# The first tap of a four-tap depthwise convolution moved from TensorE to VectorE and ScalarE

**Profile.** One profiled execution on the slowest core, in us unless ns is written; L12 is line 12 of the kernel. 1 busy time (PEld: TensorE's weight loads), 2 busy tenths in 40 slices (PEclk: granted clock), 3 DMA queues, 4 the chain that ended last, 5 costly groups with the idle time before them and its releaser, 6 DMA issues.

```text
span 2792.3 us, 66442 instructions; the slowest of 8 cores (2775.0 to 2792.3 us)
## 1 busy us (share of the span) xinstructions
PE 2697.6 (97%) x23628; PEld 1799.8 (64%) x23628; DVE 1221.5 (44%) x2277; ACT 1338.9 (48%) x3060; POOL 983.3 (35%) x1358
## 2 busy tenths in 40 slices
PE   5999999999989999999999999979999999999998
PEld 2445455555558887666666666646767677777775
DVE  2335667777765555555555555531111111111111
ACT  2555544454445555777777777742323222222221
POOL 3544555555531111222222222243333333333332
PEclk9999999999999999999999999989999999999999
DMA  9886777555436546577774444394111111111110
GB/s 168 186 180 161 151 153 148 134 125 130 112 78 117 92 96 122 95 141 137 148 133 115 91 99 95 100 224 132 47 50 47 50 47 50 47 50 47 51 47 35
DMA packets 417633, 295.26 MB, mean 106 GB/s; under 512 B 348960, under 2 KB 357408, under 8 KB 416800
## 3 DMA queue, kind: packets, MB, share of 16 engines
q1 hardware_dynamic: 400832, 238.54, 36.5%
q0 software_dynamic: 16480, 52.47, 11.1%
HBM read 183.10 MB, written 75.76 MB: 93 GB/s over the span
## 4 chain that ended last, share of the span: by engine, by line
PE 92%; DMA 3%; DVE 1%; ACT 1%; issue 1%; POOL 1%; SPq 0%; POOLq 0%; DVEq 0%; ACTq 0%
PE ps L754 23%; PE ps L1160 16%; PE ps L1141 15%; PE ps L893 13%; PE ps L1008 8%; PE ps L918 5%; PE ps L930 4%; PE ps L975 1%; DMA arena<-arena 1%; DMA arena<-w_scr 1%; DMA arena<-xin 1%; PE ps L807 1%; DMA arena<-hnT_scr 1%; PE ps L790 1%; PE ps L792 1%
## 5 line engine op out<-in xcount | busy, mean ns | idle before, releaser
L754 PE MATMUL ps<-arena 128*128 128x512 bf16 x3104 | 694.1, 382 | 37.8 <-DMA arena<-arena 28.1
L754 PEld LDWEIGHTS ps<-arena 128*128 128x128 bf16 x3104 | 299.6, 98 | 386.2 <-issue 48.3
L1141 PEld LDWEIGHTS ps<-arena 128*128 128x128 bf16 x8192 | 461.6, 98 | 8.6 <-issue 1.3
L720 POOL TENSOR_TENSOR arena<-arena 128x512 bf16<-128x512 bf16 x256 | 278.4, 1088 | 532.0 <-ACT arena L1432 532.0
L1141 PE MATMUL ps<-arena 128*128 128x128 bf16 x8192 | 464.1, 219 | 1.0 <-DVE arena L1793 1.0
L1160 PE MATMUL ps<-arena 128*128 128x512 bf16 x2048 | 447.2, 379 | 2.2 <-DMA arena<-w_scr 2.2
L893 PE MATMUL ps<-arena 128*128 128x256 bf16 (+1 forms) x3712 | 442.8, 273 | 5.4 <-DMA arena<-hnT_scr 5.2
L1432 ACT ACTIVATE arena<-ps 128x512 bf16<-128x512 f32 x256 | 151.9, 594 | 611.0 <-PE ps L1141 528.2
L893 PEld LDWEIGHTS ps<-arena 128*128 128x128 bf16 x3712 | 360.6, 99 | 50.0 <-issue 6.6
L1160 PEld LDWEIGHTS ps<-arena 128*128 128x128 bf16 x2048 | 199.0, 98 | 236.8 <-issue 2.7
L1718 DVE SCALAR_TENSOR_TENSOR ps<-arena,ps 128x256 f32<-128x256 bf16 (+1 forms) x464 | 202.4, 482 | 235.3 <-PE ps L918 234.3
(11 more groups left out here) (156 smaller groups left out, 2841.1 us busy)
## 6 DMA issues: line engine op xcount, KB each, us to landing
arena<-xin SPq DMA_DIRECT2D x97, 512.0 KB, 4.3
hnT_scr<-arena SPq DMA_DIRECT2D x65, 256.0 KB, 2.9
arena<-hnT_scr SPq DMA_DIRECT2D x65, 256.0 KB, 4.7
w_scr<-w_ff POOLq DMA_DIRECT2D x16, 1024.0 KB, 12.7
hmid_scr<-arena SPq DMA_DIRECT2D x32, 512.0 KB, 3.1
arena<-hmid_scr SPq DMA_DIRECT2D x32, 512.0 KB, 3.6
out<-arena SPq DMA_DIRECT2D x32, 512.0 KB, 2.9
arena<-w_in POOLq DMA_DIRECT2D x56, 256.0 KB, 5.9
```

Source lines behind the costliest of these rows:

```text
L720: e.tensor_tensor(out=flat(uT[(U + j) % 2][:, 4 * g:4 * g + 4, :]), in0=relu[n % 2], in1=relu[n % 2], op=ALU.mult).then_inc(S["c_u"], 1)
L754: m = e.matmul(bank(c % 3), lhsT=hnT[i % 3][:, kc, :], rhs=wR[:, kc, c0:c0 + 512], start=(kc == 0), stop=(kc == 7))
L1141: m = e.matmul(bank((0, 1, 6)[n % 3])[:, k * T:(k + 1) * T], lhsT=w1g[g][:, kc, k * T:(k + 1) * T], rhs=h2T[j % 2][:, kc, :], start=(kc == ...
```

**Starting point.**

| | before |
|---|---|
| time, median of 3 | 2795.06 us (2791.22 to 3245.87) |
| profiled execution: time, span of the slowest core | 2794.01 us, 2792.3 us |
| PE / DVE / ACT / POOL busy | 97% / 44% / 48% / 35% |
| the same in the prefix stage, 970 to 1020 us | 50.0 / 24.3 / 27.3 / 6.9 of 50 us |
| the same in the full tiles, 1400 to 1600 us | 198.9 / 119.1 / 142.4 / 52.6 of 200 us |
| share of the chain that ended last: PE, and of it line 918 | 92%, 5% |

**Computes.**

```python
def _ssd(z, xbc, dt_raw, valid, conv_w, conv_b, ...):
    conv = lax.conv_general_dilated(
        xbc, conv_w[:, None, :].astype(xbc.dtype), window_strides=(1,),
        padding=[(SSD_CONV - 1, 0)], dimension_numbers=('NWC', 'WIO', 'NWC'),
        feature_group_count=SSD_CONV_DIM)          # SSD_CONV = 4
    xbc = jax.nn.silu(conv + conv_b) * valid[None, :, None]
```

**Patch.** A new step `pre` writes the first tap, xcb times a weight per channel, to the bank: VectorE for even blocks n, ScalarE for odd ones. TensorE then only adds the second and third tap (four matmuls with start=False), and VectorE adds the last as before. What `conv` waited for (the copy, the bank) is now waited for by `pre`. The diagonals shrink from 48 to 32, the banks of a full tile's four blocks become 2, 6, 3, 2, and a few neighbouring matmul groups set start only on the first piece of their bank.

```diff
-    VBANK = [(6, 2, 3, 2)[(n - NB0[UP + 1]) % 4] if n >= NB0[UP + 1] else 6 if n >= 5 and n % 2 == 1 else 2 for n in range(NB0[U])]
+    VBANK = [(2, 6, 3, 2)[(n - NB0[UP + 1]) % 4] if n >= NB0[UP + 1] else 6 if n >= 5 and n % 2 == 1 else 2 for n in range(NB0[U])]
+    def bank_free(n):
+
+        w = [("r_y", NF)] if n == 5 else []
+        if n >= NB0[UP + 1]:
+
+            j = (n - NB0[UP + 1]) // 4
+            if VBANK[n] == 6:
+                w.append(("s_ym", 2 * j + 2))
+            if VBANK[n] == 3:
+                w.append(("s_ya", 2 * j + 1))
+        return w
...
+                e.wait_ge(S["s_preD" if n % 2 == 0 else "s_preA"], n // 2 + 1)
                 off = 128 if u == 0 else 0
                 for k in range(2):
                     blk = 2 * b + k
-                    for w in range(3):
-                        m = e.matmul(bank(VBANK[n])[:, k * 256 + off:k * 256 + 256], lhsT=diag[:, blk * 3 + w, :],
-                                     rhs=xcb[:, blk, w + off:w + 256], start=(w == 0), stop=(w == 2), skip_group_check=True)
+                    for w in (1, 2):
+                        m = e.matmul(bank(VBANK[n])[:, k * 256 + off:k * 256 + 256], lhsT=diag[:, blk * 2 + w - 1, :],
+                                     rhs=xcb[:, blk, w + off:w + 256], start=False, stop=(w == 2), skip_group_check=True)
                 m.then_inc(S["s_conv"], 1)
...
-                        e.wait_ge(S["s_silu"], 2 * min(ZB[j] - 3, NB0[U]))
+                        e.wait_ge(S["s_silu"], 2 * min(ZB[j] - 2, NB0[U]))
...
+            def pre(u, b):
+
+                n = NB0[u] + b
+                if n % 2 == 0:
+                    return
+                off = 128 if u == 0 else 0
+                e.wait_ge(S["s_take"], n + 1)
+                if VPREV[n] >= 0:
+                    e.wait_ge(S["s_silu"], 2 * (VPREV[n] + 1))
+                for nm, val in bank_free(n):
+                    e.wait_ge(S[nm], val)
+                for k in range(2):
+                    blk = 2 * b + k
+                    m = e.activation(out=bank(VBANK[n])[:, k * 256 + off:k * 256 + 256], in_=xcb[:, blk, off:256], func=AF.Copy,
+                                     scale=C("cw")[:, 4 * blk:4 * blk + 1])
+                m.then_inc(S["s_preA"], 1)
...
@@ ACT, full tiles @@
                 if more:
                     take(u + 1, b0)
+                    pre(u + 1, b0)
...
                     take(u + 1, b0 + 1)
+                    pre(u + 1, b0 + 1)
                     silu(u + 1, b0)
                 if more:
                     take(u + 1, b0 + 2)
+                    pre(u + 1, b0 + 2)
                     silu(u + 1, b0 + 1)
                 if more:
                     take(u + 1, b0 + 3)
+                    pre(u + 1, b0 + 3)
...
@@ DVE: the same pre for even n, by this instruction @@
+                    m = e.tensor_scalar(out=bank(VBANK[n])[:, k * 256 + off:k * 256 + 256], in0=xcb[:, blk, off:256],
+                                        scalar1=C("cw")[:, 4 * blk:4 * blk + 1], scalar2=None, op0=ALU.mult)
+                m.then_inc(S["s_preD"], 1)
...
@@ DVE, prefix stage @@
                         tap(u, b - 1)
                     elif u > 0:
                         tap(u - 1, nbk(u - 1) - 1)
+                    pre(u, b)
...
@@ DVE, full tiles @@
                 mt(j, 2)
                 mt(j, 3)
+                if more:
+                    pre(u + 1, b0)
                 if j < NF - 1:
                     weigh_x(NP + j)
...
                 if more:
                     tap(u + 1, b0)
+                    pre(u + 1, b0 + 1)
                 if j < NF - 1:
                     state(j, 0)
                     state(j, 1)
                 if more:
                     tap(u + 1, b0 + 1)
+                    pre(u + 1, b0 + 2)
                 if j < NF - 1:
                     to_bf(j + 1)
                 if more:
                     tap(u + 1, b0 + 2)
+                    pre(u + 1, b0 + 3)
                     tap(u + 1, b0 + 3)
```

More of the change, by code:

```diff
@@ L86 @@
     "s_h0", "s_h1", "s_xB0", "s_xB1", "s_ysT0", "s_ysT1", "s_ysT2", "s_yr0", "s_yr1", "s_yr2", "s_xr0", "s_xr1", "s_hs0", "s_hs1",
-    "s_diag", "s_proj", "s_take", "s_halo", "s_conv", "s_tap", "s_silu", "s_xw", "s_st", "s_H", "s_Hbf", "s_Hd",
+    "s_diag", "s_proj", "s_take", "s_preA", "s_preD", "s_halo", "s_conv", "s_tap", "s_silu", "s_xw", "s_st", "s_H", "s_Hbf", "s_Hd",
     "s_pz", "s_sz", "s_sel", "s_LT", "s_cb", "s_mask", "s_MT", "s_yd", "s_yo", "s_ym", "s_ya", "s_g", "s_ysq", "s_rs", "s_ynb",
@@ L167, in build_program @@
     DTt = at(180480, [NH, T], BF16)
-    diag = at(114944, [48, T], BF16)
+    diag = at(114944, [32, T], BF16)
     xcs = [at(127232 + 8192 * k, [2, 16, T], BF16) for k in range(2)]
@@ L790, in attend @@
                         e.matmul(bank(5 + h)[:, k * T:(k + 1) * T], lhsT=PT[:, hd, :], rhs=v[i % 2][:, hd * DK:(hd + 1) * DK],
-                                 start=True, stop=False, skip_group_check=True)
+                                 start=(k == 0), stop=False, skip_group_check=True)
                         m = e.matmul(bank(5 + h)[:, k * T:(k + 1) * T], lhsT=qT[:, hd, :], rhs=Sbf[:, hd, :],
@@ L1027, in ydiag @@
                     o = bank(3 + h)[:, k * T:(k + 1) * T]
-                    e.matmul(o, lhsT=xcs[u % 2][:, t, blk, :], rhs=dskd[:, blk, :], start=True, stop=False, skip_group_check=True)
+                    e.matmul(o, lhsT=xcs[u % 2][:, t, blk, :], rhs=dskd[:, blk, :], start=(k == 0), stop=False, skip_group_check=True)
                     for q in range(2):
@@ L1042, in yoff @@
                     m = e.matmul(bank(5 + h)[:, k * 256:(k + 1) * 256], lhsT=xcs[u % 2][:, t, 12 + g, :], rhs=Hbf[:, g * 256:(g + 1) * 256],
-                                 start=True, stop=True, skip_group_check=True)
+                                 start=(k == 0), stop=True, skip_group_check=True)
                 m.then_inc(S["s_yo"], 1)
@@ L1361, in act @@
                     take(u, b)
+                    one = VPREV[NB0[u] + b] == NB0[u] + b - 1
+                    if not one:
+                        pre(u, b)
                     if b > 0:
@@ L1365, in act @@
                         silu(u - 1, nbk(u - 1) - 1)
+                    if one:
+                        pre(u, b)
                 f_step(u)
@@ L1620, in f_step, with pre @@
                     e.tensor_copy(out=splits[:, :, 32:48], in_=by16(to)).then_inc(S["b_v"], 1)
+            def pre(u, b):
+                n = NB0[u] + b
+                if n % 2 == 1:
+                    return
+                off = 128 if u == 0 else 0
+                e.wait_ge(S["s_take"], n + 1)
+                if VPREV[n] >= 0:
+                    e.wait_ge(S["s_silu"], 2 * (VPREV[n] + 1))
+                for nm, val in bank_free(n):
+                    e.wait_ge(S[nm], val)
+                for k in range(2):
+                    blk = 2 * b + k
+                    m = e.tensor_scalar(out=bank(VBANK[n])[:, k * 256 + off:k * 256 + 256], in0=xcb[:, blk, off:256],
+                                        scalar1=C("cw")[:, 4 * blk:4 * blk + 1], scalar2=None, op0=ALU.mult)
+                m.then_inc(S["s_preD"], 1)
             def make_diag(k0, k1):
@@ L1625, in make_diag @@
                 for k in range(k0, k1):
-                    m = e.tensor_scalar(out=diag[:, k, :], in0=ident, scalar1=cw[:, k // 3, k % 3:k % 3 + 1], scalar2=None, op0=ALU.mult)
-                if k1 == 48:
+                    m = e.tensor_scalar(out=diag[:, k, :], in0=ident, scalar1=cw[:, k // 2, 1 + k % 2:2 + k % 2], scalar2=None, op0=ALU.mult)
+                if k1 == 32:
                     m.then_inc(S["s_diag"], 1)
@@ L1692, in dve @@
                 if i in (N - 2, N - 1):
-                    make_diag(0 if i == N - 2 else 24, 24 if i == N - 2 else 48)
+                    make_diag(0 if i == N - 2 else 16, 16 if i == N - 2 else 32)
                 if j >= 0:
```

**Predicted.** The prediction took TensorE to bound the kernel where the change acts. Of at most 62 us, 12 us in the prefix stage and 15 us in the full tiles were to survive, 27 us in sum: 2768 us, between 2745 and 2795.

**Outcome.** About level: a run takes 0.21% more time than it did.

| | before | after |
|---|---|---|
| time, median of 20 runs each | 2792.86 us | 2801.01 us |
| ratio of after to before | | 1.0021, 95% interval 1.0012 to 1.003 |
| profiled execution, span of the slowest core | 2792.3 us | 2795.2 us |
| prefix stage, mean of 8 cores | 298.9 us | 304.2 us |
| 30 full tiles with convolutions, mean of 8 cores | 709.7 us | 709.4 us |

The kernel became slightly slower. (The medians also hold some disturbed runs; the ratio leaves them out and is the number to go by, 0.2% or 6 us.) The two stages are measured in the traces from the first projection of the stage to the first `select`, and from there to the first `select` of the 31st tile. The loss stands in the prefix stage, 5.3 us; the full tiles gained nothing.

A forecast was written before the change was run, and what follows sets the result against it.

The forecast's parts named there:

- the 15 us that the 30 full tiles were to gain: Full tiles: of 1.26 us of TensorE work saved per tile, about 0.5 us was expected to survive, 30 x 0.5 = 15 us.
- the 12 us that the prefix stage was to gain: Prefix stage: a gain of 24 us less 56 x 0.22 = 12 us of new wait at VectorE's blocks.
- A matmul is worth 0.11 us: All convolutions: six matmuls take 0.66 us, 0.11 us each, so removing 464 matmuls saves 51 us of TensorE.
- The swap of banks: Full tiles: the first convolution uses a bank free long before, so TensorE's 0.38 us stand goes, 30 x 0.38 = 11 us.
- A pair costs like the tap's: VectorE and ScalarE: 116 added pairs each, every pair priced like the existing tap's at 0.88 us, ahead of the convolution.
- The loop through ScalarE and VectorE: Full tile: exps, mask products, y and tap, SiLU; slack 0.99 + 0.76 = 1.75 us, against about 1.7 us of added pairs.
- The third block's first tap behind tap and state: Full tile: this later first tap, together with pairs costing a full 0.88 us and the loop, might add 0.7 us per tile.
- the strongest way to the other side: Full tiles: full-cost pairs, the loop and the third block's later first tap add 0.7 us each tile; kernel near 2804 us.
- VectorE's two steps: Prefix stage, VectorE's 56 blocks: tap then first tap, 1.96 us with handover under a 1.74 us projection, 0.22 us of wait.

**Why the prediction was wrong.**

The forecast was 2768 us, 27 us or 1% faster; measured was 0.2% slower, about 6 us. Two terms of the forecast failed: the 15 us that the 30 full tiles were to gain (they gained 0.3 us) and the 12 us that the prefix stage was to gain (it lost 5.3 us). What the change removes and what a pair costs were read rightly. Where the pairs would be waited for was not, and this is the main cause of the outcome: **the first taps stand in the in-order rows of VectorE and ScalarE, ahead of results for which TensorE comes just in time.** In a full tile that cost 0.60 us before the third convolution, every tile, and 1.08 us before `cb`, TensorE's first product on the channels of a finished unit, every second tile: 30 x 0.60 + 15 x 1.08 = 34 us, against 30 x 0.87 + 30 x 0.3 = 35 us saved. The tiles took 709.4 us instead of 709.7 us. In the prefix stage the first twelve blocks lost 6.1 us and the rest came out even, 304.2 us instead of 298.9 us.

Point by point:

- *A matmul is worth 0.11 us, a third of them 51 us.* Right: a convolution is 0.22 us shorter wherever nothing is waited for.
- *The swap of banks frees a tile's first convolution from VectorE's `y_off`, 11 us.* The mechanism is right and measured alone: with the two lines of the swap put into the old kernel and nothing else, the 30 tiles took 701.6 us instead of 709.7 us and the kernel 2780.9 us, 0.39% faster. The size was 8 us and not 11, since the one row it was read from showed 0.38 us and the average wait was 0.29 to 0.32 us.
- *A pair costs like the tap's, 0.88 us.* Right: 0.87 us on VectorE and on ScalarE, two instructions of 128x256 each. The page "VectorE: DVE Perf Modes" of the Trainium skill, section "Why PSUM operands drop a tier", says that an operand in PSUM caps the mode of a VectorE instruction, at 1x for fp32; the trace agrees, as the one-input first tap with its fp32 output in the bank takes the 0.87 us of the two-input last tap.
- *The loop through ScalarE and VectorE has 1.75 us of slack and takes 1.7 us of pairs, so about 0.5 us a tile survives, 15 us.* This step failed. It treated every tile alike and took slack as one sum over the loop. But slack is used up at each result by itself. In every second tile `cb` needs the very last SiLU of ScalarE's row, which in the old kernel was done just in time; the 0.99 us that ScalarE idled later, before its exps, lies behind that point and could not help. Moving that one pair from ScalarE to VectorE, the same work, took the wait from 1.08 us to nearly nothing and the 30 tiles to 693.7 us, the kernel to 2780.84 us, 0.43% faster than before.
- *The third block's first tap behind tap and state.* It was named only as a part of the strongest way to the other side, at 0.7 us a tile together with the loop, and was left out of the sum. It was 0.60 us in every tile. With that block's three taps back on TensorE as well, odd tiles got shorter by 0.37 us, the wait less the two matmuls, and even tiles by 0.03 us, as `cb` took up the rest.
- *In the prefix stage VectorE's two steps cost 0.22 us of wait in every second block, so 12 us of 24 survive.* This step failed too, and by more. The wait itself is there: 0.33 us, as the handovers took 0.41 us together and not 0.2, and the two pairs 1.66 us and not 1.76. It falls on two of VectorE's three blocks in a unit of six, so that its sum, 0.66 us a unit, came out as forecast, by luck. Two terms were missing. VectorE weighs x behind its first taps, which holds up the states by another 0.58 us per unit; with it a unit saves 0.10 us and not 0.7. And the start was priced like the middle, though its first five blocks share one bank and the first convolution waits behind the retention stage's last products; the first twelve blocks lost 6.1 us. With the whole stage's convolutions put back on TensorE it took 298.2 us and the kernel ran as before (ratio 0.9999).

What stays open: how much of the 6.1 us at the start is the lower clock (0.67 to 0.86 instead of 0.90 to 1.00 from 820 to 840 us) and how much the waits themselves; and why, with only the first twelve blocks' convolutions back on TensorE, their 6.0 us came back as 2.8 us of the stage (TensorE waited 2.2 us longer for VectorE's first taps further on) and the kernel's time did not move. Nor was a kernel tried with the prefix stage's convolutions on TensorE and both mends of the full tiles (last pair on VectorE, third block on TensorE). By the stages it would be some 7 us below the 2776.07 us that these two mends gave, about 2769 us; that is an estimate from 298.2 and 305.5 us for the prefix stage.

**What to carry to other kernels.**

When work leaves the engine that is always busy, look not at how idle the receiving engine is but at its row: for each thing that stands behind the new instruction, find who takes it and how long before it is needed it is now done. Do this for every kind of iteration, since a dependence that closes a unit may be tight in every second one only. Time a change of two parts by its parts: here two lines of it were worth 0.4% by themselves, and the other part cost more than that.

That a late wait passes on fits the page "PSUM — Partial Sum Buffer" of the Trainium skill, section "Engine vs sequencer instructions", which calls the queues of ScalarE, VectorE and GpSimd strictly first in, first out: by that rule a late wait holds up all that is behind it. The trace agrees: with ScalarE's squares of y moved behind its last SiLUs, GpSimd's root of the squares came late, and with it the copies behind it of the columns that the next unit needs (the halo), for which ScalarE stood 10.4 us in 200 us.

**What the runs showed of the hardware.**

- A VectorE `tensor_scalar` from bf16 in SBUF to fp32 in PSUM, 256 columns, took as long as the `scalar_tensor_tensor` that reads and writes the bank, 0.87 us the pair; one input less bought nothing. ScalarE's copy with a scale took the same 0.87 us.
- A chain across engines in the prefix stage: 0.71 us from TensorE's first matmul of a convolution to VectorE's tap, 0.79 us from there to the next block's first tap, 1.02 us from there to TensorE's next convolution, 2.52 us in all. Of it 0.15 us lies between the end of VectorE's pair and TensorE's first matmul on it (956.29 to 956.44 us).
- At the start of the prefix stage the granted clock was lower in both kernels: 0.74 to 0.83 over the 8 cores from 800 to 820 us before, 0.66 to 0.84 after. From 820 to 840 us it was 0.90 to 1.00 before and 0.67 to 0.86 after. The length of the longest stand just ahead does not put the cores in order: with 5.4 us from one matmul's start to the next a core had 0.82, with 2.9 us another had 0.68.
